# A decoder layer on eight cores: transposes in four banks, slots, weight requests and W_out loads moved

## The chip, the cores and the metric

One Trainium2 chip. The program runs on its 8 cores (cores 0 to 3 on one die, 4 to 7 on the other), and no core waits for another. The metric is the device time in microseconds of the slowest core. Engines are named as in the profile: PE multiplies matrices (PEld loads its weights), ACT is ScalarE, DVE is VectorE, POOL is GpSimd, SP is SyncE, which here only issues transfers.

## The reference, cut to what matters

```python
h = rmsnorm(x, norm_g)                      # x: 8192 tokens x 2048
a, b, gate, fq, fk, fv, f_logit, fox_gate, mq, mem_gate = split(h @ w_in)
u = causal_depthwise_conv(a * sigmoid(b), conv_w, conv_b)        # 31 taps, 512 channels
y_conv = (silu(layernorm(u)) @ w_conv_pw) * silu(gate)
y_fox = fox_attention(fq, fk, fv, logf) * silu(fox_gate)         # 8 heads, causal, blocks of 128
y_mem = memory_attention(mq, mk, mv) * silu(mem_gate)            # 256 memory tokens, 4 heads
x = x + concat(y_conv, y_fox, y_mem) @ w_out
return rmsnorm(x, final_g)
```

## The kernel before

Each core owns 8 blocks of 128 tokens (token block c + 8j) and computes their whole output row. The program has two parts.

**First part (`p2_*`, the first 391 us).** All work on the core's own 1024 tokens that isn't attention. Twelve tiles of 128 rows come in: 8 own (`x_own`), 2 of halo for the convolution (`x_halo`), 2 of memory tokens (`mem`), through four buffers `xb`, loaded by SP. For tile t, slot `("N", t)` is the norm: ACT squares and takes a root (L675, L677), DVE multiplies to `hb` (L800). Slot `("T", t)` is 16 transposes on PE (L578) in two halves, into the two PSUM banks `pT`; even tiles are copied out by ACT (L683), odd ones by DVE (L813). Half a tile may be transposed once the same half of the tile before it has been copied out (`tr_evac(t - 1, half)`, L575).

Slot `("A", n)` is accumulation n: 16 matmuls into one of four banks `pmm`, then an eviction. The list `accs` says which: kind, weight group `wi`, column tile `t`, query chunk `qc`. Kinds `b` and `a` are the convolution's inputs (`b` evicted through a sigmoid by ACT, L740; `a` multiplied in by DVE, L860); chunk 2 is the halo. The other kinds are `mq`, `mk`, `mv` (memory attention), `fg`, `mg` (gates, evicted by ACT at L755 and L757), `q`, `g`, `lm`, `lq` (sums over channels for the layer norm, done by PE), `ymt` (transposes of the memory result) and `pw`. One list, `oslots`, written by hand, gives the order; PE, ACT and DVE walk the same list, each doing its share, in order. So a slot that waits on one engine holds up everything behind it on that engine.

The convolution is 124 DVE instructions (4 channel groups of 31 taps, L784 and L788), each over the result of the one before, issued in pieces ahead of the evictions of `("a", 3)` and the rest after the last of them (L863), then three adds (L868). `("FV", k)` and `("FK", k)` are ACT's copies of a row block of w_in, times the norm's gain, to bf16 (L699, L711); their input comes through three buffers `xp` in a ring (`ring_load`), issued by SP when the item three before is done. `("S0", i)` squares a piece of x (L262) through the same ring. In the last stretch `r` = 0 to 15 walk `q` accumulations with the memory attention: `MS` is scores and their exponential (L588, L690), `MP` the product with `mv` into `pT`, reused as `pam` (L603), and DVE's division into `ymem` (L826). MP r waits for `ymem` of r - 2 (L596). Between them stand `LS` (squares for the layer norm), `RS` and `SR` (roots, with the reciprocal of 512 columns on DVE, L835) and `U` (normalising, L841, L843).

POOL issues the weight groups (`wb`, six buffers, two halves each): groups 1 to 4 at once after tile 3 has landed, group 5 when 10 tiles are normalised, the others when their buffer comes free (L551 to L555).

**Second part (`p4_*`).** 17 stages n. Stage n projects V and K of chunk n (512 tokens, L1031, L1045), and between these matmuls runs the attention ticks of chunk n - 1 (L1066 scores, L1154 and L1157 exponentials on ACT, L1079 product). During V of stage n ACT also squares the 8 pieces of chunk n + 1 (`SQ`, L262, again through `xp`). Stage 16 is the product with W_out (L1097). Its 16 row blocks are loaded by POOL: six once `s_y` is 48 and the last `xT` chunk was requested, the eighth once all squares are done (`s_xsq` of 128, L1004), one after `s_y` of 56, the last eight when V of stage 15 is done.

Of the kernel before, what the change touches and what calls it, by code (L numbers as in the profile page):

```python
# [25 lines left out]
NCH = 16  # L26
# [156 lines left out]
def build_nc():  # L183
# [32 lines left out]
    with es:  # L216
# [64 lines left out]
        with p2:  # L281
# [33 lines left out]
            pSm = [ps(p2, f"pSm_{i}", [128, 512], F32) for i in range(2)]  # L315
            uflat = uext[:].rearrange("p c j t -> p (c j t)")
# [58 lines left out]
            oslots += [("N", 0), ("N", 1), ("T", 0), ("N", 2), ("T", 1), ("N", 3), ("T", 2), ("N", 4), ("T", 3), ("N", 5), ("N", 6), ("N", 7)]  # L375
            def put_qc(kind, wi, qc):
                for t in range(2):
                    put(kind, wi, t, qc)

            put_qc("b", 0, 0)
            put_qc("a", 1, 0)
            oslots += [("T", 4), ("T", 5), ("T", 6), ("T", 7), ("N", 8), ("N", 9)]
            put_qc("b", 0, 1)
            put_qc("a", 1, 1)
            put("b", 2, 0, 0)
            put("b", 2, 0, 1)
            oslots += [("T", 8), ("T", 9), ("N", 10), ("N", 11)]
            put_qc("b", 0, 2)  # L390
            put_qc("a", 1, 2)
            put("b", 2, 1, 0)
            put("b", 2, 1, 1)
            oslots += [("T", 10), ("T", 11), ("FV", 0)]
            put_qc("b", 2, 2)
            fv, fs = 1, 0
            for t in range(2):
                for qc in range(3):
                    put("a", 3, t, qc)
                    if qc != 1:  # L400
                        oslots.append(("FV", fv))
                        fv += 1
            for wi in range(4, 16):
# [3 lines left out]
                behind = {"mq": (1, 3), "fg": (2, 5, 7) if wi == 12 else (2, 5), "mg": (2, 5)}.get(kind, ())  # L407
# [16 lines left out]
            for r in range(16):  # L424
# [4 lines left out]
                if r == 2:  # L429
                    oslots.append(("LS",))  # L430
                if r in (3, 5):
                    for qc in range(2):
                        put("lm" if r == 3 else "lq", None, 0, qc)
# [17 lines left out]
            for i in range(8):  # L451
                put("pw", None, i // 2, i % 2)

# [81 lines left out]
            def p2_gpsimd(e):  # L535
# [15 lines left out]
                for wi in range(1, 5):  # L551
                    load(wi)
                e.wait_ge(s_h, 10)
                for wi in range(5, 20):
# [11 lines left out]
            def p2_tensor(e):  # L566
                for slot in oslots:
                    if slot[0] == "T":
# [4 lines left out]
                        for half in range(2):  # L573
                            if t > 0:
                                e.wait_ge(*tr_evac(t - 1, half))  # L575
                            for kk in range(8):
                                k = half * 8 + kk
                                inst = e.transpose(out=pT[half][:, kk, :], in_=hb[t % 4][:, k * 128:(k + 1) * 128], identity=ident[:])  # L578
                            inst.then_inc(s_tr, 1)
                    elif slot[0] == "MS":  # L580
                        a = slot[1]
                        qc, hh = a // 4, a % 4
                        if a == 0:
                            e.wait_ge(*nev("mv"))
                        for mt in range(2):
# [4 lines left out]
                    elif slot[0] == "MP":  # L590
# [6 lines left out]
                        else:  # L597
                            e.wait_ge(*tr_evac(10, 1))
                            e.wait_ge(*tr_evac(11, 1))
# [66 lines left out]
            def p2_scalar(e):  # L666
                e.wait_ge(s_cst, 3)
                for slot in oslots:
# [9 lines left out]
                    elif slot[0] == "T":  # L678
                        t = slot[1]
                        if t % 2 == 0:  # L680
                            for half in range(2):
                                e.wait_ge(s_tr, 2 * t + half + 1)
                                e.copy(out=tile_dst(t, half), in_=pT[half][:]).then_inc(s_trA, 1)  # L683
# [9 lines left out]
                    elif slot[0] == "FV":  # L693
                        k = slot[1]
                        if k == 0:
                            e.wait_ge(s_h, NTL)
# [73 lines left out]
            def p2_vector(e):  # L770
# [20 lines left out]
                for slot in oslots:  # L791
# [16 lines left out]
                    elif slot[0] == "T":  # L808
                        t = slot[1]
                        if t % 2 == 1:  # L810
                            for half in range(2):
                                e.wait_ge(s_tr, 2 * t + half + 1)
                                e.tensor_copy(out=tile_dst(t, half), in_=pT[half][:]).then_inc(s_trV, 1)  # L813
                    elif slot[0] == "MP":
# [9 lines left out]
                        for i in range(2):  # L824
# [3 lines left out]
                                                   op0=ALU.mult, op1=ALU.mult).then_inc(s_ym, 1)  # L828
                    elif slot[0] == "RS":
# [14 lines left out]
                    elif slot[0] == "A":  # L844
# [4 lines left out]
                        if kind == "a":  # L849
                            b_mi = accs.index(("b", wi - 1, gi, t, qc))  # L850
                            e.wait_ge(*ev_of[b_mi])
                            if gi == 1:
                                n = 3 * t + qc
                                if n == 0:
                                    e.wait_ge(d_convw, 32)
# [502 lines left out]
```

## Time and profile before

| | |
|---|---|
| three runs | 1692.12 us median (1687.3 to 1716.57) |
| the profiled execution | 1688.18 us |
| its span on the slowest core (6) | 1686.4 us, so 1.8 us lie around it |
| spans of cores 0 to 7 | 1675.4, 1682.9, 1681.8, 1672.9, 1685.5, 1675.3, 1686.4, 1677.9 |
| busy on core 6 | PE 96%, ACT 55%, DVE 45%, POOL 4% |
| PE idle or at a lower clock | mostly 0 to 120 us and 1430 to 1475 us |

PE is busy nearly everywhere, so a change is worth what it takes from the few stretches in which PE waits or runs at a lower granted clock, unless another engine's chain sets the time of that stretch. All times below are microseconds from the start of the core's span; core 6 unless said otherwise.

### The profile page before, as it was taken

To read this page: it belongs to the slowest core of one execution; us is meant where nothing else is said; L and a number is where in the kernel's file an instruction comes from. 1 tells how busy PE (TensorE), PEld (TensorE's weight loads), DVE (VectorE), ACT (ScalarE), POOL (GpSimd) and SP (SyncE) were. 2 spreads that over 40 slices of the span, in tenths; PEclk is the share of its full clock that TensorE was granted. 3 is DMA by queue.
4 is the path that set the end of the run, shared out by engine and by line. 5 is a ranking of instruction groups with operands and counts; after the bars stand their busy time and mean duration, and the time that the engine had idled before them with its cause. 6 is when DMAs were issued, how large, how long until landed. Compare 5 with 4: busy or idle time off the path is not lost.

```text
span 1686.4 us, 32783 instructions; the slowest of 8 cores (1672.9 to 1686.4 us)
## 1 busy us (share of the span) xinstructions
PE 1614.8 (96%) x10830; PEld 975.8 (58%) x10968; DVE 755.6 (45%) x1815; ACT 932.4 (55%) x1860; POOL 64.4 (4%) x101
## 2 busy tenths in 40 slices
PE   2999999999999999999999999999999999899997
PEld 1454787445565656566666656565565665555443
DVE  4349998613343444344434433343343433244443
ACT  4441334462487867677777767665654654532332
POOL 1000100012000000000000000000000001001000
PEclk9978899999999999999999999999999999999999
DMA  9976893677423233324241515154162451908542
GB/s 248 241 144 130 166 189 107 125 200 176 97 98 57 95 50 109 63 89 72 86 103 49 124 34 139 32 138 93 59 144 43 121 118 50 189 2 186 177 140 91
DMA packets 51855, 192.96 MB, mean 114 GB/s; under 512 B 8048, under 2 KB 12784, under 8 KB 44144
## 3 DMA queue, kind: packets, MB, share of 16 engines
q0 software_dynamic: 13792, 65.54, 24.5%
q1 hardware_dynamic: 33456, 121.12, 22.2%
q10 hardware_dynamic: 4448, 4.19, 0.8%
q8 instruction: 98, 1.61, 0.4%
q14 instruction: 61, 0.50, 0.1%
HBM read 243.79 MB, written 12.58 MB: 152 GB/s over the span
## 4 chain that ended last, share of the span: by engine, by line
PE 87%; DMA 6%; ACT 3%; issue 2%; DVE 1%; another core or an unknown queue 0%; POOL 0%; DVEq 0%; ACTq 0%; SPq 0%; POOLq 0%
PE pm L1045 24%; PE pm L1031 23%; PE pmm L660 10%; PE pO L1079 8%; PE pS L1066 7%; PE pm L1097 6%; PE pmm L654 4%; DMA xp<-x_all 4%; DMA wv<-w_out 2%; PE pmm L663 1%; DMA xb<-x_own 1%; PE pmm L656 0%; PE pmm L658 0%; ACT P L1157 0%; ACT xp L262 0%
## 5 line engine op out<-in xcount | busy, mean ns | idle before, releaser
L1031 PE MATMUL pm<-wv,xT 128*128 128x384 bf16 (+1 forms) x3072 | 515.5, 309 | 0.3
L1045 PE MATMUL pm<-xT,wk 128*128 128x512 bf16 x1979 | 496.0, 380 | 3.7
L1154 ACT ACTIVATE P<-pS,bdg,rstd 128x128 bf16<-128x128 f32 x512 | 233.0, 456 | 287.1 <-PE pS L1066 190.4
L1031 PEld LDWEIGHTS pm<-wv,xT 128*128 128x128 bf16 x3072 | 285.6, 98 | 117.1 <-issue 0.2
L1045 PEld LDWEIGHTS pm<-xT,wk 128*128 128x128 bf16 x2048 | 185.0, 98 | 149.1 <-issue 1.4
L1157 ACT ACTIVATE P<-pS,bnd,rstd 128x384 bf16<-128x384 f32 (+2 forms) x448 | 264.2, 590 | 0.0
L1079 PEld LDWEIGHTS pO<-V,P 128*128 128x128 bf16 x2304 | 189.2, 98 | 122.4 <-issue 8.0
L1079 PE MATMUL pO<-V,P 128*128 128x129 bf16 x2304 | 256.9, 221 | 3.1 <-DVE P L1252 1.0
L1066 PE MATMUL pS<-qT,KT 128*128 128x384 bf16 (+3 forms) x732 | 236.7, 323 | 8.9 <-ACT P L1157 8.2
L1160 ACT ACTIVATE P<-pS,bnd,rstd 128x384 bf16<-128x384 f32 (+2 forms) x256 | 169.7, 671 | 91.3 <-PE pS L1066 76.5
L1191 DVE CAST KT<-pm 128x512 bf16<-128x512 f32 x128 | 88.4, 690 | 235.7 <-PE pm L1045 233.2
L660 PE MATMUL pmm<-hTo,wb 128*128 128x512 bf16 x749 | 185.8, 408 | 7.3 <-DVE hTo L813 5.8
L1185 DVE TENSOR_SCALAR V<-pm,rstd 128x384 bf16<-128x384 f32 (+1 forms) x192 | 109.7, 571 | 180.9 <-PE pm L1031 180.9
L1252 DVE TENSOR_TENSOR P<-P,dmask 128x128 bf16<-128x128 bf16 x512 | 109.7, 220 | 173.4 <-ACT P L1154 171.9
L262 ACT ACTIVATE xp<-xp 128x1024 f32<-128x1024 f32 x128 | 134.9, 1054 | 57.0 <-DMA xp<-x_all 49.6
L788 DVE SCALAR_TENSOR_TENSOR acc<-uext,convw,acc 128x1024 f32<-128x1024 f32 x120 | 154.1, 1284 | 12.4 <-DVE acc L788 0.5
L660 PEld LDWEIGHTS pmm<-hTo,wb 128*128 128x128 bf16 x768 | 78.8, 103 | 107.3 <-issue 56.6
L1066 PEld LDWEIGHTS pS<-qT,KT 128*128 128x128 bf16 x768 | 76.4, 99 | 77.0 <-issue 17.3
L1241 DVE SCALAR_TENSOR_TENSOR O<-O,fac,pO 128x387 f32<-128x387 f32 (+2 forms) x176 | 94.6, 537 | 0.3
L654 PE MATMUL pmm<-wb,hTo 128*128 128x256 bf16 x768 | 91.5, 286 | 0.3 <-ACT gfs L755 0.3
L654 PEld LDWEIGHTS pmm<-wb,hTo 128*128 128x128 bf16 x768 | 78.5, 102 | 12.8 <-issue 0.5
L1233 DVE SCALAR_TENSOR_TENSOR O<-O,fac,pO 128x129 f32<-128x129 f32 x144 | 49.4, 343 | 28.6 <-PE pO L1079 27.4
(135 smaller groups left out, 871.7 us busy)
## 6 DMA issues: line engine op xcount, KB each, us to landing
xp<-x_all SPq DMA_DIRECT2D x128, 512.0 KB, 4.6
xT<-x_t POOLq DMA_DIRECT2D x32, 1024.0 KB, 13.1
wb<-w_pack POOLq DMA_DIRECT2D x44, 512.0 KB, 12.1
xp<-w_in SPq DMA_DIRECT2D x32, 512.0 KB, 4.9
xb<-x_own SPq DMA_DIRECT2D x8, 1024.0 KB, 13.8
xo<-x_own SPq DMA_DIRECT2D x8, 1024.0 KB, 6.4
out<-obuf SPq DMA_DIRECT2D x16, 512.0 KB, 2.7
wv<-w_out POOLq DMA_DIRECT2D x8, 512.0 KB, 20.2
```

Of the source, the lines that this page charges most:

```text
L262: e.activation(out=xp[it % 3][:], in_=xp[it % 3][:], func=AF.Square, accum_out=ssq[:, t // 4 % 2, 2 * (t % 4) + half:2 * (t % 4) + half + ...
L654: inst = e.matmul(out=pm_[:, 0:GW], lhsT=hTo[:, k, t * 128:(t + 1) * 128], rhs=w_[:, k, :], start=(k == 0), stop=(k == 15))
L660: inst = e.matmul(out=pm_[:], lhsT=w_t[:, t, k, :], rhs=hTo[:, k, qc * 512:(qc + 1) * 512], start=(k == 0), stop=(k == 15))
L788: cv.inc(e.scalar_tensor_tensor(out=a_ct, in0=uext[:, ct, :, 2 + k:130 + k], scalar=convw[:, ct, k:k + 1], in1=a_ct, op0=ALU.mult, op1=ALU ...
L1031: inst = e.matmul(out=pm[gi % 2][:, 0:w], lhsT=x_[:, k, i * 128:(i + 1) * 128], rhs=wv[:, k, c0:c0 + w], start=(k == 0), stop=(k == 15))
L1045: inst = e.matmul(out=pm[gi % 2][:], lhsT=wk[:, k, h * 128:(h + 1) * 128], rhs=x_[:, k, :], start=(k == 0), stop=(k == 15))
L1066: e.matmul(out=pS[t % 2][:, 0:128 * w], lhsT=KT[c % 2][:, h, kt * 128:(kt + 1) * 128], rhs=qT[:, h, j0 * 128:(j0 + w) * 128], start=True, ...
L1079: inst = e.matmul(out=pO[t // 4 % 2][:, bk, c0:c0 + 129], lhsT=P[t % NPB][:, s * 128:(s + 1) * 128], rhs=V[c % 2][:, kt, h, :], start=(kt ...
L1154: inst = e.activation(out=P[t % NPB][:, 0:128], in_=pS[t % 2][:, 0:128], func=AF.Exp, bias=bdg[c % 2][:, kt, h:h + 1], scale=r_)
L1157: inst = e.activation(out=P[t % NPB][:, 128:128 * w], in_=pS[t % 2][:, 128:128 * w], func=AF.Exp, bias=bnd[c % 2][:, kt, h:h + 1], scale=r_)
L1160: inst = e.activation(out=P[t % NPB][:, 0:128 * w], in_=pS[t % 2][:, 0:128 * w], func=AF.Exp, bias=bnd[c % 2][:, kt, h:h + 1], scale=r_)
L1185: e.tensor_scalar_mul(out=V[n % 2][:, i, 3 * cg:3 * cg + nh, 0:128], in0=pm[gi % 2][:, 0:nh * 128].rearrange("p (h d) -> p h d", d=128), s ...
```

## The change

1. `pTt`: even tiles are transposed into the two banks `pT`, odd ones into the two banks `pSm` (until now used only by `MS`). Tile t waits for the copies of t - 2, not t - 1. `MS` 0 and `MP` 0 exchange one wait for this.
2. The list: the transposes of tiles 4 to 9 stand between products, one tile at a time, instead of in blocks of four and two; the norms of tiles 5 to 9 are spread behind them. Tiles 10 and 11 are normalised after three `FV` and between `("b", 2)` accumulations. A new slot `CV` does the first 6 taps on DVE ahead of the norms of tiles 10 and 11. `FV` starts earlier (0, 1, 2 before tile 11), with waits on fewer tiles.
3. The last stretch: `LS`, `lm`, `lq`, `RS`, `SR`, `U` and `FK` stand two to four places later; two `FK` move behind `pw`.
4. POOL: group wi (2 to 5) is requested only when the first accumulation of group wi - 2 is finished.
5. POOL: the first six W_out loads wait for all squares too.

```diff
+            pTt = [pT, [pSm[i][:].bitcast(BF16).rearrange("p (a b) -> p a b", b=128) for i in range(2)]]
...
-            oslots += [("N", 0), ("N", 1), ("T", 0), ("N", 2), ("T", 1), ("N", 3), ("T", 2), ("N", 4), ("T", 3), ("N", 5), ("N", 6), ("N", 7)]
+            oslots += [("N", 0), ("N", 1), ("T", 0), ("N", 2), ("N", 3), ("T", 1), ("T", 2), ("T", 3), ("N", 4), ("N", 5)]
+            put("b", 0, 0, 0)
+            oslots += [("T", 4), ("N", 6)]
+            put("b", 0, 1, 0)
+            oslots += [("T", 5), ("N", 7)]
...
+            oslots.append(("FV", 0))
             put("b", 2, 1, 0)
+            oslots += [("CV", 0, 6), ("FV", 1), ("N", 10)]
             put("b", 2, 1, 1)
+            oslots += [("FV", 2), ("N", 11)]
+            put("b", 2, 0, 2)
+            put("b", 2, 1, 2)
+            oslots += [("T", 10), ("T", 11)]
...
-                if r == 2:
+                if r == 4:
                     oslots.append(("LS",))
...
-                if r in (7, 8):
-                    oslots.append(("SR", r - 7))
-                if r == 7:
+                if r in (9, 11):
+                    oslots.append(("SR", (r - 9) // 2))
+                if r == 8:
                     oslots.append(("RS",))
-                if 9 <= r < 13:
-                    oslots.append(("U", r - 9))
-                if r >= 8:
+                if r >= 12:
+                    oslots.append(("U", r - 12))
+                if r >= 10:
...
-                for wi in range(1, 5):
+                load(1)
+                for wi in range(2, 6):
+                    e.wait_ge(s_omm, min(n for n, a in enumerate(accs) if a[1] == wi - 2) + 1)
+                    if wi == 5:
+                        e.wait_ge(s_h, 10)
                     load(wi)
...
-                            if t > 0:
-                                e.wait_ge(*tr_evac(t - 1, half))
+                            if t > 1:
+                                e.wait_ge(*tr_evac(t - 2, half))
...
                 e.wait_ge(s_y, 8 * 6)
+                e.wait_ge(s_xsq, 8 * NCH)
                 for mt in range(6):
                     load_wo(mt, d_wo)
-                e.wait_ge(s_xsq, 8 * NCH)
```

PE at the start of the program, before. `hb_72` to `hb_75` are the four buffers of normalised tiles (tile t is in buffer t mod 4), `hTo_78` the transposed own tiles, `wb_79` and `wb_80` the groups 0 and 1; x16 is one tile's transposes or one accumulation.

```order
L578 MATMUL pT<-ident_43,hb_75 128x128 x16
L660 MATMUL pmm<-hTo_78,wb_79 128x512 x32
L660 MATMUL pmm<-hTo_78,wb_80 128x512 x32
L578 MATMUL pT<-ident_43,hb_72 128x128 x16
L578 MATMUL pT<-ident_43,hb_73 128x128 x16
L578 MATMUL pT<-ident_43,hb_74 128x128 x16
L578 MATMUL pT<-ident_43,hb_75 128x128 x16
L660 MATMUL pmm<-hTo_78,wb_79 128x512 x32
```

The same place now (line numbers of the changed file):

```order
L600 MATMUL pSm<-ident_43,hb_75 128x128 x16
L682 MATMUL pmm<-hTo_78,wb_79 128x512 x16
L600 MATMUL pT<-ident_43,hb_72 128x128 x16
L682 MATMUL pmm<-hTo_78,wb_79 128x512 x16
L600 MATMUL pSm<-ident_43,hb_73 128x128 x16
L682 MATMUL pmm<-hTo_78,wb_80 128x512 x16
L600 MATMUL pT<-ident_43,hb_74 128x128 x16
L682 MATMUL pmm<-hTo_78,wb_80 128x512 x16
L600 MATMUL pSm<-ident_43,hb_75 128x128 x16
L682 MATMUL pmm<-hTo_78,wb_79 128x512 x32
```

Tiles 4 to 7 moved from one block behind four accumulations to one behind each.

ACT ahead of the last own-tile products, before: the norms of tiles 10 and 11 (`hb_74`, `hb_75`), evictions of `b` into `uext_94`, the copy of tile 10 (`hmT_91`), the first `FV` (`wv_54`).

```order
L683 COPY hTh_85<-pT 128x8x128 x2
L675 ACTIVATE hb_74,ss_115<-xb_68 128x2048
L677 ACTIVATE ss_115<-ss_115,cst_48 128x1
L675 ACTIVATE hb_75,ss_116<-xb_69 128x2048
L677 ACTIVATE ss_116<-ss_116,cst_48 128x1
L740 ACTIVATE uext_94<-pmm 128x8x32 x2
L740 ACTIVATE uext_94<-pmm 128x4x128 x2
L683 COPY hmT_91<-pT 128x8x128 x2
L699 ACTIVATE wv_54<-xp_62,gcol_49 128x1024
```

And now:

```order
L763 ACTIVATE uext_94<-pmm 128x8x32 x2
L722 ACTIVATE wv_54<-xp_62,gcol_49 128x1024
L763 ACTIVATE uext_94<-pmm 128x4x128
L722 ACTIVATE wv_54<-xp_63,gcol_49 128x1024
L697 ACTIVATE hb_74,ss_115<-xb_68 128x2048
L699 ACTIVATE ss_115<-ss_115,cst_48 128x1
L763 ACTIVATE uext_94<-pmm 128x4x128
L722 ACTIVATE wv_54<-xp_64,gcol_49 128x1024
L697 ACTIVATE hb_75,ss_116<-xb_69 128x2048
L699 ACTIVATE ss_116<-ss_116,cst_48 128x1
L763 ACTIVATE uext_94<-pmm 128x8x32 x2
L705 COPY hmT_91<-pT 128x8x128 x2
```

The two norms moved behind two evictions of `b` and three `FV`, with a sigmoid between the roots.

DVE at the same place now. The tap instructions are those that write `acc_76`; before, all of them stood behind the copy into `hmT_91`.

```order
L807 TENSOR_SCALAR acc_76<-uext_94,convw_103,convp_104 128x1024
L811 SCALAR_TENSOR_TENSOR acc_76<-uext_94,convw_103,acc_76 128x1024 x5
L823 SCALAR_TENSOR_TENSOR hb_74<-xb_68,ss_115,mgrep_71 128x2048
L823 SCALAR_TENSOR_TENSOR hb_75<-xb_69,ss_116,mgrep_71 128x2048
L836 COPY hmT_91<-pSm 128x8x128 x2
L811 SCALAR_TENSOR_TENSOR acc_76<-uext_94,convw_103,acc_76 128x1024 x6
```

Six taps stand ahead of the two norms; the other 118 still stand behind the copy of tile 11.

## Rows read from the trace of the kernel before

**Rows 1.** The chain that ended last: start, us, what; 0 to 120 us.

```profile
38.97 13.44 PE pmm L660 x49
...
55.44 0.46 PE pT L578 x8
...
63.63 11.94 PE pmm L660 x49
...
87.74 0.48 ACT uext L740
...
91.96 9.87 PE pmm L663 x64
```

**Rows 2.** Timeline, 24 to 40 us: start, us, instruction, idle before and releaser.

```profile
29.21 1.86 PE L578 MATMUL pT<-ident,hb 128*128 128x128 bf16 x16 [2.72 <-DVE hTo L813]
...
37.17 1.28 DVE L813 COPY hTo<-pT 128x1024 bf16<-128x1024 bf16 x2
```

**Rows 3.** Timeline of ACT and DVE, the norms of tiles 10 and 11.

```profile
90.07 1.92 ACT L675 ACTIVATE hb<-xb 128x2048 bf16<-128x2048 f32 x1
...
92.16 1.28 ACT L677 ACT_TABLE_LOAD   x1
...
96.72 2.35 DVE L800 SCALAR_TENSOR_TENSOR hb<-xb,ss,mgrep 128x2048 bf16<-128x2048 f32 x1
```

**Rows 4.** Timeline of all engines, from the convolution's start to its end.

```profile
114.32 0.80 DVE L784 TENSOR_SCALAR acc<-uext,convw,convp 128x1024 f32<-128x1024 f32 x1
115.23 15.17 DVE L788 SCALAR_TENSOR_TENSOR acc<-uext,convw,acc 128x1024 f32<-128x1024 f32 x11
...
254.30 1.06 ACT L262 ACTIVATE xp<-xp 128x1024 f32<-128x1024 f32 x1 [5.23 <-DMA xp<-x_all]
...
280.54 0.38 PE L588 MATMUL pSm<-mqT,mkT 128*128 128x512 bf16 x1
...
286.57 1.23 DVE L868 TENSOR_TENSOR mean<-acc 128x1024 f32<-128x1024 f32 x1
...
290.63 0.61 DVE L826 SCALAR_TENSOR_TENSOR ymem<-pT,rec,gmem 128x128 bf16<-128x128 f32 x2
...
292.00 0.39 PE L603 MATMUL pT<-mv,pTm 128*128 128x129 bf16 x4
```

**Rows 5.** Core 2: PE's waits over the span (us, times, longest).

```profile
PE pT L603 <- DVE ymem L826: 20.8, 2, 16.9
```

**Rows 6.** A window on core 6: length; PE, PEld, DVE, ACT, POOL; clock; DMA, GB/s.

```profile
100.00:120.00 20.00, 18.87 (x118) 11.40 (x118) 7.25 (x9) 6.56 (x9) 2.11 (x4) 0.81 0.76 132
```

**Rows 7.** The same view of core 2.

```profile
100.00:120.00 20.00, 18.84 (x134) 11.55 (x132) 15.01 (x14) 6.63 (x8) 1.07 (x2) 1.00 1.02 214
```

**Rows 8.** Timeline, 318 to 356 us, the last stretch of the first part.

```profile
326.65 3.35 DVE L835 RECIPROCAL rstd<-rstd 128x512 f32<-128x512 f32 x1 [3.81 <-ACT rstd L722]
...
330.71 0.39 PE L603 MATMUL pT<-mv,pTm 128*128 128x129 bf16 x4 [3.94 <-DVE ymem L826]
330.94 5.30 PE L660 MATMUL pmm<-hTo,wb 128*128 128x512 bf16 x15
...
336.74 3.62 PE L660 MATMUL pmm<-hTo,wb 128*128 128x512 bf16 x16
...
353.20 1.05 PE L635 MATMUL pmm<-ident,ymem 128*128 128x128 bf16 x16 [1.14 <-DVE ymem L826]
```

**Rows 9.** Windows of stages 13 and 14 of the second part.

```profile
1364.00:1429.00 65.00, 64.05 (x428) 39.15 (x431) 26.93 (x96) 34.50 (x85) 1.37 (x3) 1.00 0.44 102
1429.00:1501.00 72.00, 65.29 (x414) 38.38 (x417) 23.39 (x85) 34.47 (x85) 4.45 (x9) 0.98 0.63 118
```

**Rows 10.** ACT's waits, 1360 to 1470 us: total, times, longest.

```profile
ACT xp L262 <- DMA xp<-x_all: 17.3, 7, 4.2
```

**Rows 11.** Timeline of POOL, 1350 to 1570 us.

```profile
1429.72 3.19 POOL L999 DMA_DIRECT2D O<-w_out  x6
```

**Rows 12.** Timeline of SP's queue on core 6.

```profile
55.36 32.83 SPq L523 DMA_DIRECT2D uinc<-uinc  x1
```

**Rows 13.** Timeline of core 2, its first FV.

```profile
104.71 1.15 ACT L699 ACTIVATE wv<-xp,gcol 128x1024 bf16<-128x1024 f32 x1 [1.04 <-DMA xp<-w_in]
```

More of the change, by code:

```diff
@@ L406, in build_nc @@
                 put_group(wi)
-                behind = {"mq": (1, 3), "fg": (2, 5, 7) if wi == 12 else (2, 5), "mg": (2, 5)}.get(kind, ())
+                behind = {"mq": (1, 3), "fg": (2, 5), "mg": (2, 5)}.get(kind, ())
                 if wi == 13:
@@ L452, in build_nc @@
                 put("pw", None, i // 2, i % 2)
+                if i in (3, 7):
+                    oslots.append(("FK", fk))
+                    fk += 1
+            assert fk == 16
             wbuf = [wi % 6 if wi < 18 else wi % 2 for wi in range(len(groups))]
@@ L550, in p2_gpsimd @@
                 load_half(0, 1)
-                for wi in range(1, 5):
+                load(1)
[3 more added lines that the diff above has]
+                        e.wait_ge(s_h, 10)
                     load(wi)
-                e.wait_ge(s_h, 10)
-                for wi in range(5, 20):
+                for wi in range(6, 20):
                     load(wi)
@@ L682, in p2_scalar @@
                                 e.wait_ge(s_tr, 2 * t + half + 1)
-                                e.copy(out=tile_dst(t, half), in_=pT[half][:]).then_inc(s_trA, 1)
+                                e.copy(out=tile_dst(t, half), in_=pTt[0][half][:]).then_inc(s_trA, 1)
                     elif slot[0] == "MS":
@@ L694, in p2_scalar @@
                         k = slot[1]
+                        if k in (0, 3, 7):
+                            e.wait_ge(s_h, {0: 9, 3: 10, 7: NTL}[k])
                         if k == 0:
-                            e.wait_ge(s_h, NTL)
                             e.wait_ge(d_gcol, 16)
@@ L812, in p2_vector @@
                                 e.wait_ge(s_tr, 2 * t + half + 1)
-                                e.tensor_copy(out=tile_dst(t, half), in_=pT[half][:]).then_inc(s_trV, 1)
+                                e.tensor_copy(out=tile_dst(t, half), in_=pTt[1][half][:]).then_inc(s_trV, 1)
                     elif slot[0] == "MP":
@@ L828, in p2_vector @@
                                                    op0=ALU.mult, op1=ALU.mult).then_inc(s_ym, 1)
+                    elif slot[0] == "CV":
+                        e.wait_ge(d_convw, 32)
+                        e.wait_ge(*ev_of[max(m for m, a in enumerate(accs) if a[:2] == ("a", 1))])
+                        conv(slot[1], slot[2])
                     elif slot[0] == "RS":
@@ L853, in p2_vector @@
                                 n = 3 * t + qc
-                                if n == 0:
-                                    e.wait_ge(d_convw, 32)
-                                    e.wait_ge(*ev_of[max(m for m, a in enumerate(accs) if a[:2] == ("a", 1))])
-                                conv(0 if n == 0 else 10 + 2 * n, 12 + 2 * n)
+                                conv(6 if n == 0 else 10 + 2 * n, 12 + 2 * n)
                             e.wait_ge(s_omm, mi + 1)
```

40 lines of the change are left out of this document (21 added, 19 removed).

## The prediction

> **What bounds the kernel now.** I read the page first: PE is busy 96% of the span, so only its gaps and its stretches of lower clock can be won. The chain that ended last shows them in the first part [rows 1]: the first product starts at 38.97; between the end of the fourth accumulation (55.44) and the fifth (63.63) stand the transposes of tiles 4 to 7; at 87.74 to 91.96 those of tiles 8 and 9. The timeline shows why the first is late [rows 2]: tile 2's transposes idle 2.72 us for DVE's copy of tile 1, which stands behind a norm, and tile 3's copy stands behind the norm of tile 4 and starts at 37.17.
>
> The second thing to see is that PE is not alone in setting the first part. The convolution starts on DVE at 114.32 and its last tap ends at 286.57 [rows 4]: 124 taps in 172.3 us, 1.38 us each (15.17 for 11), without a pause. Only then come three adds and the first division into `ymem` at 290.63, for which MP 2 waits (PE at 292.00). PE came to the first MS at 280.54, after a stop in which ACT waited 5.23 us for a piece of x. On core 2 the granted clock of 100 to 120 us is 1.00 [rows 7], on core 6 0.81 [rows 6], between the levels of 1.2 and 2.4 GHz; core 2's PE arrives much earlier and waits 16.9 us for the same `ymem` [rows 5]. So up to MP 2 the time is set by the later of PE and DVE's chain, and the two are nearly level on core 6.
>
> The windows show the third place: stage 13 of the second part takes 65 us with PE busy 64.05, stage 14 takes 72 us with 65.29 at a clock of 0.98 [rows 9]. In it ACT waits up to 4.2 us at a time, 17.3 in all, for pieces of x [rows 10], since six W_out loads were issued at 1429.72, at the stage's start [rows 11]. ACT's squares stand ahead of its exponentials, so PE's ticks wait with them.
>
> **The change part by part, on core 6.**
>
> *Start.* With four banks and the norm of tile 3 ahead of the copy of tile 1, DVE ends norm 3 at about 31.1 (the norm of tile 2 ends at 28.5, then 0.15 + 0.1 + 2.35), copies tile 1 until 32.4; tile 3 is transposed from 31.8 to 33.4 and copied by 34.2. First product: about 34.3, not 38.97: 4.7.
>
> *Tiles 4 to 7.* Four accumulations take 55.44 - 38.97 = 16.5; four tiles of transposes at 1.22 take 4.9; after tile 7 its copy shows for about 1 us. Hidden otherwise: norm 6 is ready at about 48.8 (ACT takes it behind the first `b`), and its transposes are due at 49.9. So the fifth accumulation starts at 34.3 + 16.5 + 4.9 + 1.9 = 57.6, against 63.63: 6.0 in all. Tiles 8 and 9 then cost 2.45 instead of 4.2: 1.8 more, 7.8 at the mark 91.96.
>
> *Tile 11, the new order.* Here part is given back. PE now ends the halo products of `a` at 101.92 - 7.8 = 94.1, `b` of group 2 at 98.3 and 102.5, its halo at 106.8, where tile 10 is due. ACT starts norm 10 behind the eviction at 98.3 (0.6) and an FV (1.15 [rows 13]), at 100.0; the norm is 1.92 + 0.2, a table load of 1.28 and 0.3 [rows 3]; back to the sigmoid 1.28 + 0.6, an FV 1.1, norm 11 the same again: 110.4. DVE adds 2.6: `hb` of tile 11 at 113.1. PE, due at 108, waits 5 us. Its copy ends at 115.2. Before, the table load stood in no chain; now three do.
>
> ScalarE's price is a place where a rule and the row differ. The row has 1.28 for the load, and the next instruction starts at once. The Trainium skill ("ScalarE: Activation LUTs", section "What ACT_TABLE_LOAD costs") budgets about 2.66 us for every switch, a load plus a drain; by it tile 11 would come 3 x 1.38 = 4.1 us later and the sum be 4.1 worse. I take the row.
>
> *Convolution.* Six taps run ahead, in DVE's idle time from about 94.5 to 102.3: 0.91 + 5 x 1.38 = 7.8. The remaining chain is 172.3 - 7.8 = 164.5, from 115.3 to 279.8, and the first `ymem` at 283.8 (4.06 later), MP 2 at 284.5. PE, with 3.5 left of its gain at 117.9 and without the stop for x (three FV are done earlier, so the pieces are requested earlier), would be at MP 2 at 292.0 - 3.5 - 5.4 = 283.1. DVE decides by about 1 us. **Gain at MP 2: 7.5 us**, not the 13 that PE's own gaps add up to. Bounds: 3 (tile 11 is 4 us later) to 14 (tile 11 comes as early as on core 2, where the convolution starts 9 us before core 6's).
>
> *Last stretch.* From MP 2 to the first `ymt` took 353.20 - 292.00 = 61.2 [rows 8], in it 3.9 of waiting for `ymem`, behind a reciprocal of 3.35 and table loads, and a slow accumulation (5.30 against 3.62), as PE had idled. Spread over r = 9 and 11 the roots stop no MP. But U now runs at r = 12 to 15, 2.5 us each beside 0.9 of `ymem` in steps of 3.7 to 4.1, behind the second reciprocal, which by my count ends 8.4 after MP 11: DVE is then 4 us behind at MP 15, so PE waits about 4 us ahead of `ymt`. 61.2 - 3.9 - 1.7 - 1.1 + 3.9 = 58.4, and a slow accumulation may follow there. **Gain 2** (bounds -1 to 6).
>
> *W_out.* The seven loads now go out when the last square is done, about 27 us into stage 14, and nothing else is requested until the stage ends; stage 16, which needs them, is 100 us away. Stage 14 then takes what 13 takes, 64.6: **gain 7.3** (bounds: 5, if the pieces still come late behind `xT` as in stage 13, to 8).
>
> *Weights.* Group 2 is requested at about 39 and first used after 75, group 3 at 50 for 107, group 4 at 80, group 5 at 120 for 150: the median landing is 12 us. Nothing, and in return fewer transfers lie ahead of SP's. If a group came late, PE would wait by its lateness.
>
> Sum for core 6: 7.5 + 2 + 7.3 = 16.8; 1688.18 - 16.8 = **1671.4 us**. The profiled execution stands 3.9 below the median of the runs, which holds one of 1716.57; against the fastest run it is 0.9 above. Core 4 (1685.5) shows the same pattern, the others are shorter and gain less, so core 6 or 4 stays the slowest.
>
> **The rivals.**
>
> *PE's gains all count* (0.12). If tile 11 is not held up, or the clock stays at 1.00 as on core 2, the convolution goes on at 107 to 109, and MP 2 comes 14 us earlier: 1688.2 - 14 - 2 - 7.3 = 1665, or 1662 with a good last stretch. For: cores 2 and 3 run so. Against: six of eight cores have 0.81.
>
> *Tile 11 comes later still* (0.20). FV 0 stands in ACT ahead of both norms and needs `xp`, whose first request stands on SP behind a transfer that blocks the queue for 32.83 us, to 88.2 [rows 12]. On core 2 FV 0 waited, and started at 104.71 [rows 13]. In the new order every us that it starts after 98 delays norm 11 and the convolution by as much. At 104.7: 1671.4 + 6.7 = 1678; with a table switch dearer in the chain up to 1682. For: the same order of requests. Against: two to four fewer weight halves lie ahead, so SP should be free by 80.
>
> *The same wait decides against the change* (0.04): it ends slower than before if FV 0 starts later than 98 + 16.8 = 115, since each us from there is a loss: at 120, 1693. Against: the transfers ahead of it are the same or fewer.
>
> *The clock* (0.03). By the row, 0.81 is over before 260 us. If it lasted until the end of the first part, the 107 us from MP 2 on would cost 107 x (1/0.81 - 1) = 25 more: 1696. That is what the Trainium skill says ("TensorE: Matmul & The Clock Gate", Part 1): a current limit takes a die whose cores run dense matmuls to 13/16 and holds it while the load lasts; the rows have the same 0.81, but lose it while PE is still dense, so I give it little.
>
> **How the numbers follow.** The forecast (1665 to 1677) has 0.61. The range must reach into the rival of tile 11 and most of the first rival: 1662 to 1681 holds about 0.8. A difference of 2% (34 us) is about what a measurement of this kernel can tell from no change. Faster than that, below 1654, none of the cases gives: 0.03 for what I have not seen. Slower by 2%: 0.02. Same: 0.95.
>
> **What would show it.** First product at 34 to 35; fifth accumulation at 57 to 58; PE idle 4 to 6 us for the norm of tile 11; seventh tap at 114 to 116; three adds at 279 to 281; a wait of about 4 us ahead of `ymt`, none at r = 9; stage 14 within 1.5 us of stage 13, and ACT's waits for x in it under 5 us. Wrong if DVE's chain starts later than 118, if FV 0 waits, if stage 14 stays above 68 us, or if a weight group releases PE.

## The result, and the profile after

| | kernel before | kernel changed |
|---|---|---|
| median of the runs | 1703.74 us (4 runs, 1687.3 to 1716.57) | 1707.35 us (4 runs, 1705.87 to 1937.36) |
| profiled execution | 1688.18 us | 1705.87 us |
| slowest span, mean clock of that core | 1686.4 us, 0.978 | 1704.3 us, 0.960 |

The ratio of the changed kernel to the one before is 1.0102, 95% interval [1.0065, 1.0138]: slower by 1%. Runs in which a die fell far behind (a core under a mean clock of 0.95, as in the run of 1937.36) are left out of the counts of undisturbed runs below, and the ratios also leave out single runs well above the others of their kernel. Here those are 1715.36 and 1716.57 of the kernel before: 1.0102 compares the changed kernel with its two other runs, while these two lie 8 to 9 us above the changed kernel. The forecast was 1671.4 us with a range of 1662 to 1681; 1707 lies outside it, on the other side of the kernel before. It is within 2% of no change, where the forecast put most of its chance.

The view of the cores of the changed kernel (span, mean granted clock) says where to look:

```profile
core 0: 1674.8 us, clock 0.978
...
core 2: 1659.3 us, clock 0.990
...
core 6: 1704.2 us, clock 0.960
```

The eight cores run the same program and stand 45 us apart, in steps that go with the clock, two cores at a time: 0.990 (cores 2, 3), 0.978 (0, 1), 0.960 (4 to 7). Core 0 has the forecast's span, give or take 5 us; core 6 is 29.4 us longer. In the windows of core 6 (length; PE, PEld, DVE, ACT, POOL; clock; DMA, GB/s) two stretches of 0.81 stand where the kernel before had one:

```profile
102.00:110.00 8.00, 3.57 (x21) 2.45 (x22) 5.09 (x6) 7.96 (x10) 0.00 (x0) 0.58 0.21 54
110.00:114.00 4.00, 4.00 (x20) 1.75 (x18) 3.69 (x4) 0.36 (x1) 0.73 (x2) 1.00 0.95 221
...
116.00:120.00 4.00, 4.00 (x25) 2.51 (x23) 3.90 (x4) 0.00 (x0) 1.51 (x3) 0.81 1.04 166
...
276.00:280.00 4.00, 4.00 (x37) 3.39 (x35) 1.23 (x1) 2.02 (x5) 0.00 (x0) 1.00 0.28 72
```

```profile
350.00:352.00 2.00, 2.00 (x22) 2.00 (x20) 1.19 (x1) 2.00 (x6) 0.00 (x0) 0.50 1.09 141
...
354.00:358.00 4.00, 4.00 (x20) 1.85 (x19) 0.00 (x0) 2.01 (x3) 2.06 (x1) 1.00 1.00 258
358.00:360.00 2.00, 2.00 (x10) 0.85 (x8) 0.00 (x0) 2.00 (x3) 0.00 (x0) 0.84 0.88 340
...
514.00:518.00 4.00, 4.00 (x26) 2.10 (x24) 0.58 (x3) 2.86 (x7) 0.00 (x0) 0.81 0.70 137
...
520.00:524.00 4.00, 4.00 (x30) 2.20 (x28) 0.76 (x3) 2.91 (x6) 0.00 (x0) 1.00 0.00 0
```

Both have the same face: PE stops, the clock is 0.50 (1.2 of 2.4 GHz) for a few us, comes back to 1.00 with PE full, and some 5 to 7 us later falls to 0.81 and stays there: 114 to 276 us the first time, 359 to 519 the second. In the kernel before there was one such stretch, from 69 to 230 us ([rows 6] lies in it). Core 0 makes the same stop at 350, and stays at full clock behind it:

```profile
348.00:354.00 6.00, 4.41 (x36) 2.87 (x37) 3.68 (x6) 3.95 (x8) 1.04 (x1) 0.72 0.86 129
...
366.00:380.00 14.00, 14.00 (x67) 6.31 (x66) 0.00 (x0) 8.27 (x10) 0.00 (x0) 1.00 0.51 152
```

160 us of dense matmuls at 0.81 instead of 1.00 cost 160 x 0.19 = 30 us, and that is the difference between cores 6 and 0 (29.4).

A stop alone does not bring the stretch. Core 2 makes the stop at 350 too, and a longer one at 203 us, at whose end the clock is 0.50 as well. From 218 us on it is at full clock (timeline of PE, then a window):

```profile
211.16 51.10 PE L676 MATMUL pmm<-wb,hTo 128*128 128x256 bf16 x442 [7.92 <-ACT gfs L778]
```

```profile
220.00:260.00 40.00, 40.00 (x369) 35.86 (x367) 36.72 (x30) 16.19 (x38) 1.06 (x2) 1.00 0.65 159
```

The landmarks of core 6, in the timelines of PE and DVE (start, us, engine, line, instruction, count, idle before and releaser). They answer to [rows 1, 4, 8]:

```profile
34.05 5.72 PE L682 MATMUL pmm<-hTo,wb 128*128 128x512 bf16 x16 [0.94 <-DVE hTo L836]
...
57.85 2.32 PE L682 MATMUL pmm<-hTo,wb 128*128 128x512 bf16 x10 [1.23 <-DVE hTo L836]
...
100.00 1.05 PE L600 MATMUL pT<-ident,hb 128*128 128x128 bf16 x16 [2.10 <-DVE hb L823]
106.43 1.87 PE L600 MATMUL pSm<-ident,hb 128*128 128x128 bf16 x16 [5.38 <-DVE hb L823]
...
279.52 0.59 PE L611 MATMUL pSm<-mqT,mkT 128*128 128x512 bf16 x2
...
291.19 0.39 PE L625 MATMUL pT<-mv,pTm 128*128 128x129 bf16 x4
...
348.87 3.52 PE L657 MATMUL pmm<-ident,ymem 128*128 128x128 bf16 x32 [3.40 <-DVE ymem L849]
```

```profile
89.06 6.84 DVE L811 SCALAR_TENSOR_TENSOR acc<-uext,convw,acc 128x1024 f32<-128x1024 f32 x5
...
109.01 8.22 DVE L811 SCALAR_TENSOR_TENSOR acc<-uext,convw,acc 128x1024 f32<-128x1024 f32 x6
...
273.39 1.23 DVE L892 TENSOR_TENSOR mean<-acc 128x1024 f32<-128x1024 f32 x1
...
283.90 0.17 DVE L845 RECIPROCAL rec<-pT 128x2 f32<-128x2 f32 x1 [6.62 <-PE pT L625]
284.17 0.61 DVE L849 SCALAR_TENSOR_TENSOR ymem<-pT,rec,gmem 128x128 bf16<-128x128 f32 x2
```

The first product and the fifth accumulation come when they were forecast. DVE's chain ends 13.2 us earlier than before (273.39 against 286.57), and it brings nothing: PE is at `MS` 0 at 279.52 against 280.54, at MP 2 at 291.19 against 292.00. The whole of the first part up to MP 2 gained 0.8 us on this core, not 7.5.

### The profile page after: what moved, and what is told of

The parts are those of the page before. It is cut to its first block, busy times and chain, and to the rows that moved or that the text cites. A ratio compares the mean times of both kernels' runs of the same rounds, so it can differ in the third digit from the quotient of the medians.

```text
span 1704.3 us, 32791 instructions; the slowest of 8 cores (1659.3 to 1704.3 us)
## 1 busy us (share of the span) xinstructions
PE 1639.5 (96%) x10829; PEld 987.0 (58%) x10968; DVE 755.2 (44%) x1815; ACT 941.1 (55%) x1866; POOL 64.5 (4%) x101
## 4 chain that ended last, share of the span: by engine, by line
PE 88%; DMA 4%; issue 2%; ACT 2%; DVE 2%; another core or an unknown queue 0%; POOL 0%; DVEq 0%; ACTq 0%; SPq 0%; POOLq 0%
PE pm L1055 25%; PE pm L1069 24%; PE pmm L682 9%; PE pO L1103 8%; PE pS L1090 7%; PE pm L1121 6%; PE pmm L676 6%; DMA wv<-w_out 2%; DMA xb<-x_own 1%; DMA xp<-x_all 1%; DMA grep<-norm_g_rep 1%; DVE hb L823 1%; PE pmm L685 1%; PE pmm L680 0%; PE pmm L678 0%
## 5 line engine op out<-in xcount | busy, mean ns | idle before, releaser
L1055 PE MATMUL pm<-wv,xT 128*128 128x384 bf16 (+1 forms) x3072 | 527.6, 315 | 0.3
L1069 PE MATMUL pm<-xT,wk 128*128 128x512 bf16 x1979 | 501.3, 383 | 3.8
L1055 PEld LDWEIGHTS pm<-wv,xT 128*128 128x128 bf16 x3072 | 289.8, 99 | 123.3 <-issue 1.1
L676 PE MATMUL pmm<-wb,hTo 128*128 128x256 bf16 x768 | 100.7, 304 | 0.0
L676 PEld LDWEIGHTS pmm<-wb,hTo 128*128 128x128 bf16 x768 | 83.2, 108 | 17.0
```

The lines of the kernel that those rows point to most:

```text
L676: inst = e.matmul(out=pm_[:, 0:GW], lhsT=hTo[:, k, t * 128:(t + 1) * 128], rhs=w_[:, k, :], start=(k == 0), stop=(k == 15))
L1055: inst = e.matmul(out=pm[gi % 2][:, 0:w], lhsT=x_[:, k, i * 128:(i + 1) * 128], rhs=wv[:, k, c0:c0 + w], start=(k == 0), stop=(k == 15))
L1069: inst = e.matmul(out=pm[gi % 2][:], lhsT=wk[:, k, h * 128:(h + 1) * 128], rhs=x_[:, k, :], start=(k == 0), stop=(k == 15))
```

## The experiments

Twelve sets of runs, in three groups; each group ran on one chip together with the kernel before. Three sets of the second group repeat kernels that were already measured. The chips differ: on that of the first group nearly no run showed a lasting 0.81, on the other two it came by pairs of cores as above. So the first group prices the parts without the clock, and the other two ask for the clock's cause.

### First group: the parts without the lasting 0.81

*e1_last_as_before*: the changed kernel with part 3 undone (the last stretch's list as before).

> The changed kernel with the order of the last stretch (r = 0 to 15, and the two FK behind pw) put back as it was before. Theory A (the idle of 3.4 us ahead of ymt, followed at once by dense products, starts the second long stage at a granted clock of 0.81, 352 to 510 us, that costs some 30 us on the cores that have it): the wait ahead of ymt shrinks to about 1 us, another of 4 us comes back near r = 8, and most runs are without the second stage: all cores at 0.978 or above, about 1676 to 1680. Rival B (the second stage comes from the first one, which the moved transposes shifted from 66..224 to 106..264): the second stage stays, 1705 to 1712. Rival C (the second stage falls on some runs whatever the kernel): the share of cores at 0.960 is about that of the kernel before in the same rounds.

*e2_last_alone*: the kernel before with part 3 alone. *e3_wout_alone*: the kernel before with part 5 alone:

```diff
                 e.wait_ge(s_y, 8 * 6)
+                e.wait_ge(s_xsq, 8 * NCH)
                 for mt in range(6):
                     load_wo(mt, d_wo)
-                e.wait_ge(s_xsq, 8 * NCH)
```

> The kernel before with only the order of the last stretch changed. Theory A: wait of 3 to 4 us ahead of ymt, second stage at 0.81 in most runs, 1705 to 1715. Rival B: no second stage beyond what the kernel before has; 1688 - 3 = about 1685. Rival C: as the kernel before in the same rounds, about 3 us faster.

> The kernel before with only the W_out loads moved behind the last square. All theories: stage 14 as long as stage 13 (64 to 65 us between the cumulative sums of two stages instead of 68 to 73), ACT's waits for pieces of x in it under 5 us, 4 to 8 us faster core by core at the same clock; nothing changes in the first part. The prediction's term was 7.3 on core 6.

*e4_ymt_later*: the changed kernel with the block of `ymt` transposes behind the first two `g` accumulations, so that PE has work while DVE is late with `ymem`:

```diff
-            for j in range(NJ):
-                put("ymt", None, j, 0)
             for i in range(8):
+                if i == 2:
+                    for j in range(NJ):
+                        put("ymt", None, j, 0)
                 put("g", 20 + i // 4, i // 2 % 2, i % 2)
```

> The changed kernel with the eight ymt transposes moved behind the first two g accumulations, so that 7 us of products cover the wait for ymem. Theory A: PE's idle of 3.4 us is gone, the second stage at 0.81 comes in few runs or none, about 1669 to 1674 with all cores at 0.978. Rival B or C: the second stage stays in most runs, 1702 to 1706, only the 3.4 us are won.

| | median us | ratio to before (1686.51) |
|---|---|---|
| e1, parts 1, 2, 4, 5 | 1674.31 | 0.9928 [0.9914, 0.9943] |
| e2, part 3 | 1683.52 | 0.9985 [0.9975, 0.9994] |
| e3, part 5 | 1678.63 | 0.9956 [0.9943, 0.9969] |
| e4, all, `ymt` later | 1671.53 | 0.9925 [0.9898, 0.9953] |

Two terms of the sum hold. W_out: 0.44% or 7.4 us by the ratio, 7.3 forecast. The last stretch: 2.5 us, 2 forecast. The windows of e3 on core 6 (same columns), stages 13 and 14, show that both now take the same time with PE never idle, where [rows 9] had 72:

```profile
1352.00:1417.00 65.00, 65.00 (x440) 39.67 (x438) 27.46 (x96) 34.77 (x85) 1.06 (x2) 1.00 0.43 102
1417.00:1482.00 65.00, 65.00 (x432) 39.41 (x431) 24.79 (x87) 34.77 (x85) 4.76 (x9) 1.00 0.66 130
```

e1 less e3 leaves 0.28%, some 4.7 us, for the first part, where the forecast had 7.5. On cores at full clock DVE's chain sets MP 2, and its end tells the same: 277.41 on core 2 of the kernel before, 273.03 on core 2 of the changed one, 4.4 us. So without the clock the change is worth 12 to 15 us: e4 has 12.6 by its ratio, and e1 and e2 add up to 14.6. The changed kernel itself was not run on this chip. With the stretches it loses.

The expectations of this group asked for the clock's cause too (theory A: the stop ahead of `ymt` starts the second stretch), and this chip could not answer: e2 has the same stop (3.40 us on core 6), for which theory A expected 1705 to 1715, and no core shows a lasting 0.81 behind it. So on this chip a stop of that length is not enough.

### Second group: the same on a chip that shows the stretches

*c1_changed_again* is the changed kernel, *c2_ymt_later_again* is e4, *c3_last_as_before_again* is e1. *c4_tile11_later* is e4 with the transposes of tiles 10 and 11 moved behind two accumulations, so that PE doesn't stand still for the norm of tile 11:

```diff
             put("b", 2, 1, 2)
-            oslots += [("T", 10), ("T", 11)]
             fv, fs = 3, 0
             for t in range(2):
                 for qc in range(3):
                     put("a", 3, t, qc)
+                    if (t, qc) == (0, 1):
+                        oslots += [("T", 10), ("T", 11)]
```

> The changed kernel itself, beside the kernel before and the variants in the same rounds. In the last set the kernel before showed 0.99 on all cores in its undisturbed runs and no long stage at 0.81. If this set is like that: theory A (the loss is the second stage at 0.81, the rest is a gain): 1672 to 1675, some 12 us faster than before. If this set shows the first stage at 0.81 (mean clock 0.978): 1705 to 1708 with cores at 0.960. Rival B' (something else in the changed order costs 15 us at any clock): slower than before in either case.

> The changed kernel with the ymt transposes behind two g accumulations. Where the changed kernel has a second stage at 0.81: theory A expects this one without it, 1668 to 1674 with all cores at 0.978; rival (it comes anyway): 1702 to 1706. Where the clock stays up: 1 to 3 us below the changed kernel.

> The changed kernel with the last stretch as before. Theory A: no second stage where the changed kernel has one, 1674 to 1680. Where the clock stays up: 1 to 3 us above the changed kernel, as its wait at r = 8 comes back.

> As c2, and the transposes of tiles 10 and 11 moved behind the second a accumulation of group 3, so that PE no longer idles 4.5 us for the norm of tile 11. If that idle sets the moment at which the 0.81 stage begins (102..106 us), the stage begins elsewhere or not at all, and PE reaches the first MS 4 to 6 us earlier; MP 2 is held by the convolution either way, so at most 3 us in the time. Where the clock stays up: same time as c2 within 1 us, since DVE's chain sets MP 2; PE waits 5 us more for it.

| | median us (all runs) | undisturbed runs, by their slowest pair of cores |
|---|---|---|
| before | 1691.56 | 8 at 1686 to 1695 (0.978), 2 at 1714 and 1715 (0.960) |
| c1, the changed kernel | 1705.66 | 1 at 1677.7 (0.978), 6 at 1705 to 1707 (0.960) |
| c2 | 1706.45 | 1 at 1678.0 (0.978), 4 at 1705 to 1707 (0.960) |
| c3 | 1708.5 | 3 at 1682 (0.977), 4 at 1708 and 1709 (0.959) |
| c4 | 1693.33 | 2 at 1667 (0.99), 2 at 1692 and 1694 (0.975) |

c1 repeats the result, and its cores show the prices: 1658 to 1666 at 0.990, 1668 to 1677 at 0.978, 1697 to 1705 at 0.960. The first stretch costs about 11 us (part of it is hidden, since DVE's chain then decides less), the second about 27. The kernel before goes through the second stretch too (by the same mean clock of 0.960), but in 2 runs of 10, against 6 of 7. A run's time is that of the slowest core, so one pair is enough. With the same number of stretches the changed kernel is the faster one: 1677.7 against 1686 to 1695 with the first alone, 1705 to 1707 against 1714 and 1715 with both. It loses because the second has become common.

c3 missed its expectation, and speaks against a simple theory A. It has the last stretch of the kernel before, so PE stops for 3.95 us at r = 9 and for 1.14 ahead of `ymt`, as there (timeline of PE, core 4, in a run without the second stretch):

```profile
329.53 0.59 PE L622 MATMUL pT<-mv,pTm 128*128 128x129 bf16 x4 [3.95 <-DVE ymem L846]
...
353.11 1.05 PE L654 MATMUL pmm<-ident,ymem 128*128 128x128 bf16 x16 [1.14 <-DVE ymem L846]
```

It was to be without the second stretch, at 1674 to 1680, and has it in 4 of 7 runs. So the stop of 3.4 us ahead of `ymt` is not the only way into it. Whether the stop at r = 9 is the other one was not tried, and no trace holds the second stretch of c3 or of the kernel before.

c4 took the first stretch away: no pair at 0.978 in any run, and its runs without the second are 11 us under that of c2, where at most 3 were expected. c2 was to decide whether the wait ahead of `ymt` starts the second, and since 0.960 stayed it looks like a no. That reading is too quick. PE's timeline of c2, core 4, shows that the idle time had only moved:

```profile
351.44 0.83 PE L658 MATMUL pmm<-ident,ymem 128*128 128x128 bf16 x12
352.91 0.38 PE L658 MATMUL pmm<-ident,ymem 128*128 128x128 bf16 x4 [0.64 <-ACT gconv L766]
355.55 2.04 PE L658 MATMUL pmm<-ident,ymem 128*128 128x128 bf16 x16 [2.25 <-ACT ymT L783]
```

The eight `ymt` stand in a block, four banks take them, and ACT copies each out behind other work. 2.9 us of idle time are left (0.64 + 2.25), and the clock falls as before: 0.50 at 356, 0.81 from 366 to 526.

### Third group: each idle time taken away alone, and both

*d1_ymt_spread*: the changed kernel with the `ymt` in pairs, each pair behind an accumulation:

```diff
-            for j in range(NJ):
-                put("ymt", None, j, 0)
             for i in range(8):
                 put("g", 20 + i // 4, i // 2 % 2, i % 2)
+                for j in {1: (0, 1), 2: (2, 3), 3: (4, 5), 4: (6, 7)}.get(i, ()):
+                    put("ymt", None, j, 0)
```

> The changed kernel with the eight ymt transposes set in pairs behind the second to fifth g accumulation instead of in one block ahead of the first, so that PE has no idle time between 340 and 360 us (with the block moved as a whole, 2.9 us of it were left, waiting for ACT). Theory A (the idle time there starts the second stretch at clock 0.81, 350 to 515 us, worth 30 us): no core shows a mean clock of 0.960 any more, cores with the first stretch stand at 0.978, and the time is 1672 to 1678. Theory B (the second stretch follows from the first part: PE denser from 34 us on, the first stretch at 106 to 264 instead of 66 to 224): some pair of cores shows 0.960 in more than half of the runs and the time stays 1703 to 1707. Theory C (the chip alone decides): as B here, and as often in the kernel before.

*d2_tile11_alone*: the changed kernel with c4's move of tiles 10 and 11 only. *d3_tile11_and_spread*: both edits.

> The changed kernel with one edit: the transposes of tiles 10 and 11 go behind the second a accumulation of group 3, so that PE does not stand still for the norm of tile 11 at 102 us; the ymt block stays where the change has it. Theory B: no core with 0.978, the first stretch at 0.81 is gone, MP 2 waits for DVE's ymem (first ymem at 275 to 278 us on every core), most runs at 1664 to 1668; a run with the second stretch alone would be 1690 to 1695. Theory A: the first stretch is gone but the idle time of 3.4 us ahead of ymt still starts the second in most runs: 1690 to 1695 in more than half of them. Theory C: on a chip where the kernel before shows 0.978 this one does too, and stays at 1675 to 1706.

> Both edits: tile 11 put right and ymt spread. If A and B both hold a part: every run 1662 to 1666, all clocks 0.99, 40 us under the changed kernel and 22 to 24 under the kernel before. If the second stretch needs neither: still 1690 in one run out of four or so. If C: 1675 to 1706.

*d4_weights_as_before*: the changed kernel with part 4 undone:

```diff
-                load(1)
-                for wi in range(2, 6):
-
-                    e.wait_ge(s_omm, min(n for n, a in enumerate(accs) if a[1] == wi - 2) + 1)
-                    if wi == 5:
-                        e.wait_ge(s_h, 10)
+                for wi in range(1, 5):
                     load(wi)
-                for wi in range(6, 20):
+                e.wait_ge(s_h, 10)
+                for wi in range(5, 20):
```

> The changed kernel with the requests of weight groups 1 to 5 as before (1 to 4 at once, 5 behind the tenth norm). The prediction put nothing on this part: time and clocks as the changed kernel, 1703 to 1707 with 0.960 in some pair, and within 2 us of it on cores of the same clock. A rival: the earlier requests hold back the pieces of x, so that norm 10 and tile 11 come later; then PE idles more than 4.5 us ahead of tile 11 and the seventh tap comes later than 109. If instead the weights of the change came late, this one would be faster in the first 100 us.

| | median us | ratio to before (1687.72) | undisturbed runs |
|---|---|---|---|
| before | 1687.72 | | 7 at 1683 to 1689, 4 at 1715 to 1716 (0.960) |
| d1, idle ahead of tile 11 only | 1673.76 | 0.9922 [0.9907, 0.9937] | 4 at 1673 to 1674 (0.978), none at 0.960 |
| d2, idle ahead of `ymt` only | 1694.35 | 1.0045 [1.0032, 1.0058] | 6 at 1693 to 1695 (0.972 to 0.976), none at 0.978 or 0.960 |
| d3, neither | 1662.18 | 0.9851 [0.9837, 0.9866] | 4 at 1661 to 1663 (0.99), 2 at 1688 and 1691 (0.976) |
| d4, both, weights as before, 24.7 us of idle ahead of tile 10 | 1719.29 | no ratio | 4 at 1716 to 1720 (0.966) |

The two idle times are told apart. The cleanest pair is d2 and d3, on one chip, which differ in the place of `ymt` alone: all 6 runs against 2 of 6 show the second stretch. The windows of core 4, 340 to 380 us, first of d1, then of d2, then of d3:

```profile
340.00:360.00 20.00, 19.89 (x110) 9.80 (x111) 11.92 (x19) 15.87 (x21) 1.05 (x2) 1.00 0.85 217
360.00:380.00 20.00, 19.89 (x104) 9.54 (x105) 2.17 (x4) 15.08 (x19) 3.54 (x1) 1.00 0.69 215
```

```profile
340.00:360.00 20.00, 19.78 (x88) 9.15 (x89) 0.08 (x1) 14.68 (x19) 3.54 (x1) 0.85 0.71 193
360.00:380.00 20.00, 19.82 (x76) 8.26 (x76) 3.46 (x5) 8.61 (x10) 0.00 (x0) 0.81 0.49 137
```

```profile
340.00:360.00 20.00, 19.89 (x111) 9.78 (x111) 0.00 (x0) 16.76 (x23) 3.54 (x1) 1.00 0.76 212
360.00:380.00 20.00, 19.95 (x116) 11.29 (x116) 8.01 (x13) 7.16 (x10) 11.31 (x4) 1.00 0.86 248
```

In d2 the stop lies just ahead, in PE's timeline; the clock is 0.81 from 347 to 507:

```profile
337.76 3.45 PE L658 MATMUL pmm<-ident,ymem 128*128 128x128 bf16 x32 [3.40 <-DVE ymem L850]
```

The traces show this for one run of each kernel, the mean clocks for the others. With the wait ahead of `ymt` (d2), one or more pairs have the second stretch in every run; without it, d1 has none in four undisturbed runs, nor on the undisturbed die of two more. With the wait ahead of tile 11 (d1), a pair stands at 0.978, the mark of the first stretch, in every run; without (d2, c4, d3), none. d3 is the fastest kernel of the study: by its four runs at full clock 1.5% under the kernel before, 11.6 us under d1 and 32 under d2 on the same chip. What it leaves open is its two runs at 1688 and 1691, in which one pair still lost 27 us without either wait; no trace shows them.

d4 showed something else. With the weights requested as before, PE on core 6 stops for the norm of tile 10 (the view of PE's waits, 20 to 300 us: total, times, longest):

```profile
PE pT L596 <- DVE hb L819: 28.6, 3, 24.7
```

The norm is late because the first `FV` stands in ACT ahead of that norm and waits for its piece of w_in:

```profile
114.92 1.15 ACT L718 ACTIVATE wv<-xp,gcol 128x1024 bf16<-128x1024 f32 x1 [28.80 <-DMA xp<-w_in]
```

In the changed kernel the same instruction waits 2.70 us:

```profile
87.18 1.15 ACT L722 ACTIVATE wv<-xp,gcol 128x1024 bf16<-128x1024 f32 x1 [2.70 <-DMA xp<-w_in]
```

SP's queue, first of d4 and then of the changed kernel, says why; it answers to [rows 12]:

```profile
57.60 31.33 SPq L541 DMA_DIRECT2D uinc<-uinc  x1
...
91.64 32.85 SPq L521 DMA_DIRECT2D xp<-w_in  x6
```

```profile
58.33 17.14 SPq L541 DMA_DIRECT2D uinc<-uinc  x1
...
77.41 33.34 SPq L521 DMA_DIRECT2D xp<-w_in  x9
```

The 12 us between d4 and the changed kernel (1719.29 against 1707.35 and 1705.66, which other sets of runs have) understate what part 4 is worth, since d4 has no first stretch. Its cores without any stretch stand at 1679 to 1688, those of c1 at 1658 to 1666: some 21 us. d4 also shows that the first stretch does not follow a stop as such. PE on core 6 stands still for 24.66 us ahead of tile 10 (timeline), and behind it the clock is 1.00, with no 0.81 before the second stretch on any of the eight cores (window):

```profile
124.19 1.86 PE L596 MATMUL pT<-ident,hb 128*128 128x128 bf16 x16 [24.66 <-DVE hb L819]
```

```profile
140.00:230.00 90.00, 88.33 (x647) 63.05 (x645) 83.87 (x72) 23.49 (x41) 9.62 (x18) 1.00 0.77 150
```

## Why the prediction was wrong, point by point

*The clock* is the step that failed. The forecast gave it 0.03, as "If it lasted until the end of the first part", at 1696, and took everything else at the clock of [rows 6]. The first stretch did not last longer (162 us, 161 before); a second one came, behind a wait that the prediction itself had worked out: "PE waits about 4 us ahead of `ymt`". The wait was 3.40, as forecast, and was priced as 3.9 us of idle time. Its price was that and, nearly always on at least one of the four pairs of cores, another 27 to 30 us. c1's one run without the second stretch took 1677.7 us, 6.3 above the forecast of 1671.4; so of the miss of 36 us some 30 are the second stretch and some 6 the term of MP 2 (below). d1, the changed kernel with that wait filled, shows no second stretch and runs at 1673.76, though in another set of runs.

In the kernel before, PE waits 1.14 us at the same place and 3.94 at r = 9 [rows 8], and the second stretch comes in 6 of 21 undisturbed runs of the last two groups. So a stop of this length was there already, and what makes the one ahead of `ymt` so much worse stays open. The three runs known ahead held one of 1716.57, and the prediction only said that it raised the median. In hindsight it is likely to have been this second price: it lies as far above the others as the runs at 0.960 do, but its clocks are not on record.

*The rule on 13/16.* The Trainium skill ("TensorE: Matmul & The Clock Gate", Part 1) says that 13/16 of the clock is held while the dense load lasts. The level agrees, 0.81. The duration does not: both stretches end after 162 and 160 us with PE still dense, and on some pairs they never come. The prediction had reason to weigh this rule low. It was wrong to take the one stretch seen as the only one there could be.

*Start, tiles 4 to 7*: first product 34.05 (forecast 34.3), fifth accumulation 57.85 (57.6). Right.

*Tile 11*: its mechanism was right, PE waits 5.38 us for the norm (5 forecast), and its place was not: 106.4 instead of 113.1. The working carried the times of 70 to 107 us over from the kernel before, where they were at 0.81. The first stretch moved from 69 to 114, behind this very wait, so PE and ACT reached the norms 7 us earlier. Tile 10 cost 2.10 more, which no step had. The other price of a table switch, by which tile 11 would have come 4.1 us later, did not show: the four table loads of the two norms take 1.28 us each on core 6, and the next instruction starts within 0.02.

*Convolution*: 124 taps at 1.38 and six of them ahead, right. The chain ended at 273.39 and not at 279.8, for the same 7 us.

*PE at MP 2* was to be at 283.1 and came at 291.19. The failing term is the "5.4" for the stop in which ACT waited for a piece of x. The row [rows 4] is ACT's; PE ran on through it, as the trace of the kernel before shows if one asks PE:

```profile
255.87 10.31 PE L654 MATMUL pmm<-wb,hTo 128*128 128x256 bf16 x93 [0.29 <-ACT gfs L755]
```

It cost PE 0.29 us. What else PE had gained at the start went into the waits for tiles 10 and 11, 7.5 us, against 1.0 before, and into the slow clock behind them. So on a core at 0.81 PE decides, and gains 0.8: DVE was done with the adds at 277.3 and then stood idle for 6.62 us until MP 0, and by the 4.8 us that core 2 needs from its first add to MP 2 (273.03 to 277.86) it would have let MP 2 start at about 278, an estimate, 13 us earlier than PE came. On a core at full clock DVE decides and gains 4.4. "DVE decides by about 1 us" holds on neither.

*Last stretch*: from MP 2 to `ymt` 57.7 us, 58.4 forecast; MP no longer waits at r = 9. Right in time, and its wait stands ahead of the loss.

*W_out*: right. e3 has 7.4; on core 6 of the changed kernel stage 14 and V of stage 15 together take 94.5 us (1454.57 to 1549.06 by POOL's requests), 103.0 before.

*Weights*, "Nothing". Right for PE's own loads, none of which it waits for, and wrong as a whole: without part 4 the changed kernel is slower again, by 12 us in the median and by 21 on cores without a stretch (d4). The rival of tile 11 (0.20), that a late first `FV` holds up both norms, is real, and part 4 is what prevents it: SP's queue is blocked for 17.14 us, not 32.83. The prediction said so in half a sentence ("fewer transfers lie ahead of SP's") and put no number to it.

## What to carry to other kernels

A stop of PE of 3 us between dense stretches can cost ten times its length, through the clock that it comes back to. It need not: longer ones (7.92 and 24.66 us) cost no stretch here, and on one chip hardly any did. So a new stop is a risk with a price, to be given a chance in the forecast, and the cure is to put independent products into the gap (spread, with ACT's and DVE's copies in mind, not in a block). With eight cores and only the slowest one counted, the mean clock and span of every core, and the highest of the few runs known, say more than the median. Where another engine waits, ask the engine on the path whether it stopped too.

## What was not expected of the hardware

The granted clock of 0.81 comes by pairs of cores, and by chip: on one chip of the study in 1 or 2 runs of 42 (1682.91 us with a pair at 0.974, 1725.45 with 0.952), on two others on some pair in nearly every run. Where it came behind a stop of PE of 3 to 5 us, three things followed one another: 0.50 for 2 to 6 us, full clock for 4 to 8, then 0.81 for 160 to 162 us, in every trace of it that was read (core 6 of the changed kernel twice, core 4 of c2 and of d2), with PE dense at the end as at the start. A core of another pair with the same stop went back to full clock for good, and so did the cores of all four pairs behind the stops of 22.6 to 24.7 us in d4, up to the second stretch. What decides between the two is open. In the kernel before, the stretch begins at 69 us with no 0.50 ahead of it, 5 us after 8 us (56 to 64) in which PE was idle for nearly half; what starts it there was not tried. Which pair goes down changes from run to run.
